# An encoder trunk in float32 on eight cores: shifted positions, plain float32 weights from one ring

## What was changed

Cores give positions 2 to 129 counted from the start of their chunk (core 0 also 0 and 1). The program computes 130 columns: its own chunk of 128 and the first two of the right neighbour's. In the gMLP these two depend only on themselves and on each other, and are mixed by a few small VectorE operations (`extB`, `vc`, `vn`). Layer 0 then needs 132 columns (`MIX`) instead of 258, the window is 768 instead of 832, and attention has 8 main units plus a halo of 4 queries for each head. Only K and V keep the three float32r products; V has tokens as the stationary side and 512 weight columns moving. All other weights are used as plain float32 from one ring of 17 pairs, of which 14 are taken up as K, V and attention finish with the memory below them. The down projections have weights stationary, into three banks. Five of 31 convolution taps go to GpSimd.

```diff
-WIN = 832
-OLD = 448
+OUT = OWN + 2
+LEFT = 8 * CHUNK
+WIN = 12 * CHUNK
+OLD = 7 * CHUNK
 NEW = WIN - OLD
-MIX = 2 * OWN + 2
+MIX = OUT + 2
...
-ND = 3
-NW = 6
-AHEAD = 5
+EARLY = 3
+FIRST_RING = T_OUT // 2 + 3
+SLOTS = 17
+HH_SLOTS, SPLIT_SLOTS, X_SLOTS = 6, 5, 3
...
+def slot_of(n):
+    return SLOTS - EARLY + n % EARLY if n < FIRST_RING else (n - FIRST_RING) % SLOTS
...
+            def load(n):
+                if FIRST_RING <= n < FIRST_RING + HH_SLOTS + SPLIT_SLOTS:
+                    sp.wait_ge(w_used, T_V + 4)
+                elif FIRST_RING <= n < FIRST_RING + HH_SLOTS + SPLIT_SLOTS + X_SLOTS:
+                    sp.wait_ge(pv_done, NPAIR)
+                elif n >= EARLY:
+                    before = max(i for i in range(n) if SLOT[i] == SLOT[n])
+                    if T_K // 2 <= before < T_OUT // 2:
+                        sp.wait_ge(w_lo, 2 * (before - T_K // 2) + 2)
+                    else:
+                        sp.wait_ge(w_used, last_tile(before) + 1)
+                sp.dma_start(ring[SLOT[n]][:], wstream[n]).then_inc(w_in[SLOT[n]], 16)
...
+            def plain(n, half, out, src, c0, c1, kwait=None, ks=range(KB)):
+                for k in ks:
+                    if kwait:
+                        kwait(k)
+                    mm = pe.matmul(out, weights(n, half, k), src[:, k, c0:c1], start=k == 0, stop=k == KB - 1)
+                return mm
...
             # K: 2 x 384 columns, three products (4 tiles)
+                        mm = passes(bank(b + half, 0, WIN // 2), (wh[p][:, ks], wl[p][:, ks]), (hh[:, k, c], hl[:, k, c]),
+                                    k == 0, k == KB - 1)
...
             # V: per block of 128 tokens, 512 columns, three products (4 tiles)
-                    for kk in range(4):
-                        mm = three(bank(4 * (q // 2) + i // 2, i % 2 * 256, i % 2 * 256 + 256), h, W, (ALLP, 4 * (q % 2) + kk, c),
...
+                    for kk in range(2):
+                        k, ks = 2 * q + kk, slice(kk * HALF, (kk + 1) * HALF)
+                        mm = passes(bank(2 + i % 2), (value_tokens(hh[:, k, :], i), value_tokens(hl[:, k, :], i)),
+                                    (wh[e][:, ks], wl[e][:, ks]), k == 0, k == KB - 1)
...
             # values: both heads of a pair, all 132 columns
+                for b in range(5):
+                    for r in range(2):
+                        rows, h = slice(HD * r, HD * r + HD), 2 * p + r
+                        pe.matmul(bank(4 + p, 0, MIX)[rows], vf[:, b, h * HD:(h + 1) * HD], pt[:, h, b, :], start=b == 0, stop=False)
...
             # feed-forward, both layers
-                        mm = three(bank(4 + m // 2, m % 2 * 256, m % 2 * 256 + 256), W, (hidh, hidl),
-                                   (ALLP, t % NW, slice(m * P, (m + 1) * P)), (ALLP, b % 2), first, last)
+                    for m in range(KB):
+                        last = b == FB - 1 and m in (2, 5, 7)
+                        mm = pe.matmul(down_bank(m), weights(pair, b % 2, m), hid[:, b % 2, :], start=b == 0 and m % 3 == 0, stop=last)
...
             # gMLP v: features first, then turned to tokens for the norm and the mixing
+                pe.transpose(bank(4 + b // 4, b % 4 * P, (b % 4 + 1) * P), vm[:, b, 0:P], ident[:]).then_inc(v_turn, 1)
...
-    return np.concatenate([r.results[c]["out"] for c in range(CORES)], 0)[None]
+    rows = [r.results[c]["out"][:, 2 if c else 0:OUT].T for c in range(CORES)]
+    return np.concatenate(rows, 0)[:S][None]
```

More of the change, by code:

```diff
@@ L40 @@
 BANDW = 640
-NREL = 320
 MASKED = -1e30
@@ L250, in program @@
-        tB = at("tB", r_acc, [P, GB, OWN + 2])
-        rstdB = at("rstdB", r_rstd, [P, WIN])
+        rstdN = place("rstdN", [P, MIX])
+        x = place("x", [P, KB, MIX])
+        r_hf = top[0]
+        hf = at("hf", r_hf, [P, KB, GLU])
+        hn = at("hn", r_hf, [P, KB, MIX])
+        hprob = at("hprob", r_hf, [P, WIN])
+        top[0] = r_hf + 4 * KB * GLU
+        r_k = top[0]
+        r_q = r_k + 4 * NPAIR * WIN
+        r_v = r_q + 4 * NPAIR * MIX
+        r_prob = r_v + 4 * 6 * HALF
@@ new lines, in program @@
+        r_bm = r_prob + 4 * 3 * BANDW
+        r_a = r_bm + 4 * 3 * BANDW
+        r_acc = r_a + 4 * CB * GLU
+        r_accp = r_acc + 4 * CB * MIX
+        r_ath = r_accp + 4 * CB * MIX
+        r_rstd = r_ath + 4 * NPAIR * MIX
+        r_hb = r_rstd + 4 * WIN
+        r_ring = (r_hb + 4 * WIN + 31) // 32 * 32
+        K = at("K", r_k, [P, NPAIR, WIN])
+        Q = at("Q", r_q, [P, NPAIR, MIX])
+        vf = at("vf", r_v, [P, 6, HALF])
+        sqk = at("sqk", r_v + 2048, [P, 2, WIN])
+        rk = at("rk", r_v + 2048 + 8 * WIN, [P, WIN])
@@ L272, in native @@
[L272 to L281, removed]
+        acc = at("acc", r_acc, [P, CB, MIX])
+        accp = at("accp", r_accp, [P, CB, MIX])
+        ath = at("ath", r_ath, [P, NPAIR, MIX])
@@ new lines, in program @@
+        tl = at("tl", r_ath, [P, GLU])
+        tg = at("tg", r_ath + 672, [P, GLU])
+        tp = at("tp", r_ath + 1344, [P, MIX])
+        rstdB = at("rstdB", r_rstd, [P, WIN])
+        hbm = at("hbm", r_hb, [P, WIN])
+        wspr = at("wspr", r_k, [P, GG, P])
+        wsum = at("wsum", r_k + 4096, [P, GG, P])
+        bspr = at("bspr", r_k + 8192, [P, GG, P])
+        sq = at("sq", r_hb, [P, 2, MIX])
+        ssum = at("ssum", r_hb + 1056, [P, MIX])
+        r_f = r_q
+        tG = at("tG", r_f, [P, 2, MIX])
@@ L656, in _ @@
                         pe.matmul(bank(7, 0, NEW), ones[:], ssum0[:, OLD:WIN], start=True, stop=True).then_inc(st_sum, 1)
-                    if t == T_GLU + 7:
-                        pe.wait_ge(n0_sum, 2 * (KB - 1))
-                        pe.matmul(bank(6, 0, OLD), ones[:], ssum0[:, 0:OLD], start=True, stop=True).then_inc(st_sum, 1)
-            def value_tokens(i):
-                return slice(0, P) if i == 0 else slice(64 + P * (i - 1), 64 + P * i)
+            for p in range(NPAIR):
+                t = T_Q + p
+                landed(t // 2)
+                pe.wait_ge(lin_out, 2 + p // 2)
+                pe.wait_ge(gate_out, 2 + p // 2)
+                plain(t // 2, t % 2, bank(2 + p, 0, MIX), hf, MIX0 - GLU0, GLU).then_inc(w_used, 1)
@@ new lines, in query_sums, with key_sums @@
+            def query_sums():
+                pe.wait_ge(q_sq, 1)
+                pe.wait_ge(rc_in, 1)
+                for half in range(2):
+                    mm = pe.matmul(bank(6 + half, 0, 2 * MIX), heads[:], sqk[:, 0, half * 2 * MIX:(half + 1) * 2 * MIX],
+                                   start=True, stop=True)
+                mm.then_inc(q_sum, 1)
+            def key_sums(p):
+                pe.wait_ge(k_sq, p + 1)
+                if p == 0:
+                    pe.wait_ge(q_ln, 1)
+                elif p < NPAIR - 1:
+                    pe.wait_ge(k_ln, p)
+                else:
+                    pe.wait_ge(k_raw, NPAIR)
+                for half in range(2):
+                    mm = pe.matmul(key_sum_banks(p)[:, half * HALF:half * HALF + WIN // 2], heads[:], sqk[:, (p + 1) % 2, half * (WIN // 2):(half + 1) * (WIN // 2)],
+                                   start=True, stop=True)
+                mm.then_inc(k_sum, 1)
@@ new lines, in _, with scores @@
+            old_sums()
+            key_block(0)
+            root_columns()
+            query_sums()
+            for p in range(1, NPAIR):
+                key_block(p)
+                key_sums(p - 1)
+            def scores(p):
+                pe.wait_ge(k_norm, p + 1)
+                if p == 0:
+                    pe.wait_ge(q_norm, 1)
+                    pe.wait_ge(k_raw, 3)
+                    pe.wait_ge(k_ln, NPAIR - 1)
+                else:
+                    pe.wait_ge(sc_max, 2 * p)
+                for half in range(2):
+                    for r in range(2):
+                        rows = slice(HD * r, HD * r + HD)
+                        mm = pe.matmul(PS[2 + r][:, half * HALF:half * HALF + BANDW // 2], Q[rows, p, 2:2 + P],
+                                       K[rows, p, half * (BANDW // 2):(half + 1) * (BANDW // 2)], start=True, stop=True)
+                mm.then_inc(sc_done, 1)
@@ new lines, in conv_var @@
+            def conv_var():
+                pe.wait_ge(ln_sq, 1)
+                for m in range(CB):
+                    mm = pe.matmul(bank(7, 0, MIX), ones[:], lnsq[:, m, :], start=m == 0, stop=m == CB - 1)
+                mm.then_inc(ln_var, 1)
+            for i in range(6):
+                if i == 0:
+                    pe.wait_ge(k_raw, 2)
+                elif i >= 2:
+                    pe.wait_ge(v_out, i - 1)
+                for q in range(4):
+                    if i == 0:
+                        pe.wait_ge(w_lo, NPAIR + q + 1)
+                    e = (NPAIR + q) % SPLIT_SLOTS
+                    for kk in range(2):
+                        k, ks = 2 * q + kk, slice(kk * HALF, (kk + 1) * HALF)
```

(184 more changed lines are left out.)

1612 lines of the change are left out of this document (593 added, 1019 removed).

## What the kernel has to compute

```python
D_MODEL, SEQ, DEPTH = 1024, 1024, 2       # layer 0 is even, layer 1 odd
CHUNK, N_LEFT_CHUNKS = 64, 8              # attention: own chunk and the 8 before it
GMLP_CHUNK, GMLP_WIDTH, D_FF = 128, 2048, 2816
CONV_TAPS, FFN_TAPS = 31, 3

def conv_attn_mixer(h, w_in, ...):        # layer 0
    a_lin, a_gate, q, k, v = split(h @ w_in)            # 5 x 512 columns
    a = causal_dwconv(a_lin * sigmoid(a_gate), conv_w, conv_b)       # 31 taps
    a = silu(layer_norm(a, conv_ln_g, conv_ln_b))
    o = chunked_rel_attention(rms_norm(q), rms_norm(k), v, rel_bias)
    return concatenate([a, o], -1) @ w_out

def gmlp_mixer(h, w_in, ...):             # layer 1
    u, v = split(gelu(h @ w_in))                        # 2 x 2048 columns
    v = layer_norm(v)
    sv = einsum('gts,bcsgd->bctgd', tril(w_sp), v) + b_sp   # mixes within 128 positions
    return (u * sv) @ w_out

def conv_ffn(h, w_gate, w_up, dw_w, dw_b, w_down):      # both layers
    g = causal_dwconv(h @ w_gate, dw_w, dw_b)           # 3 taps: needs 2 positions to the left
    return (silu(g) * (h @ w_up)) @ w_down

def reference(x, ...):
    for layer in range(DEPTH):
        x = x + mixer[layer](rms_norm(x, mix_norm_g[layer]), ...)
        x = x + conv_ffn(rms_norm(x, ffn_norm_g[layer]), ...)
    return x
```

## Where the time went without the edit

| What | Value |
|---|---|
| Times of three runs | 675.57, 684.72, 685.06 us (median 684.72) |
| Span of the profiled execution, slowest of 8 cores | 673.4 us (the cores: 666.2 to 673.4) |
| TensorE matmul busy | 642.4 us, 95% |
| TensorE weight load busy | 594.4 us, 88% |
| VectorE, ScalarE, GpSimd busy | 364.7, 286.6, 130.1 us |
| TensorE on the chain that ended last | 88% of the span |
| Moved by DMA | 121.42 MB, mean 180 GB/s |

### Profiler output for the unedited kernel

One profiled execution on the slowest core, in us unless ns is written; L12 is line 12 of the kernel. 1 busy time (PEld: TensorE's weight loads), 2 busy tenths in 40 slices (PEclk: granted clock), 3 DMA queues, 4 the chain that ended last, 5 costly groups with the idle time before them and its releaser, 6 DMA issues.

```text
span 673.4 us, 11393 instructions; the slowest of 8 cores (666.2 to 673.4 us)
## 1 busy us (share of the span) xinstructions
PE 642.4 (95%) x4621; PEld 594.4 (88%) x4621; DVE 364.7 (54%) x724; ACT 286.6 (43%) x494; POOL 130.1 (19%) x136
## 2 busy tenths in 40 slices
PE   3689999998799999999999999999999999999998
PEld 2688899997688999999999999978899998888885
DVE  3697888963547487655555555575134103222332
ACT  5735555324635476555555555577131212111111
POOL 0830000100000054644444432252000010000000
PEclk9989999998859999999999999999999999999999
DMA  8825313202223454755555579645458795887830
GB/s 249 288 91 163 124 63 101 85 1 59 63 75 122 127 208 160 250 184 176 181 180 180 183 244 334 226 134 182 184 203 289 250 304 187 329 283 284 321 113 32
DMA packets 21667, 121.42 MB, mean 180 GB/s; under 512 B 2272, under 2 KB 5600, under 8 KB 8432
## 3 DMA queue, kind: packets, MB, share of 16 engines
q1 hardware_dynamic: 21616, 120.70, 52.4%
HBM read 120.17 MB, written 0.52 MB: 179 GB/s over the span
## 4 chain that ended last, share of the span: by engine, by line
PE 88%; DVE 4%; ACT 3%; DMA 2%; issue 2%; POOL 1%; SPq 0%; POOLq 0%; DVEq 0%; ACTq 0%
PE ps L594 53%; PE ps L623 16%; PE ps L904 6%; PE ps L1035 4%; PE ps L835 3%; PE ps L813 2%; DMA raw<-wstream 2%; DVE wl L1353 1%; PE ps L1006 1%; ACT wh L1053 1%; POOL ssum L520 1%; DVE hlA L1378 1%; DVE hhA L1376 1%; PE ps L700 0%; PE ps L832 0%
## 5 line engine op out<-in xcount | busy, mean ns | idle before, releaser
L594 PE MATMUL ps<-hx,wh 128*128 128x258 f32 (+1 forms) x704 | 127.5, 283 | 0.0
L1053 ACT ACTIVATE wh<-raw 128x1024 fp32r<-128x1024 f32 x110 | 115.3, 1052 | 25.3 <-PE ps L594 19.0
L1353 DVE TENSOR_TENSOR wl<-raw,wh 128x1024 fp32r<-128x1024 f32 x83 | 109.9, 1326 | 21.8 <-ACT wh L1053 21.6
L594 PEld LDWEIGHTS ps<-hx,wh 128*128 128x128 f32 x704 | 108.4, 188 | 0.1
L594 PE MATMUL ps<-hx,wl 128*128 128x258 f32 (+1 forms) x352 | 99.0, 281 | 0.0
L498 POOL TENSOR_TENSOR wl<-raw,wh 128x1024 fp32r<-128x1024 f32 x27 | 65.2, 2415 | 120.6 <-ACT wh L1053 120.6
L623 PEld LDWEIGHTS ps<-hf,ring 128*128 128x128 f32 x704 | 81.6, 191 | 6.8 <-issue 6.7
L623 PE MATMUL ps<-hf,ring 128*128 128x130 f32 (+1 forms) x704 | 82.3, 275 | 0.0
L1282 ACT ACTIVATE tC<-tG,par 128x256 f32<-128x256 f32 (+1 forms) x44 | 24.1, 547 | 115.9 <-DVE tG L1584 115.9
L1584 DVE TENSOR_TENSOR tG<-ps,rstdN 128x258 f32<-128x258 f32 (+1 forms) x44 | 15.8, 360 | 100.5 <-PE ps L623 57.5
L594 PEld LDWEIGHTS ps<-hx,wl 128*128 128x128 f32 x352 | 66.9, 190 | 0.0
(11 more groups left out here) (220 smaller groups left out, 1278.2 us busy)
## 6 DMA issues: line engine op xcount, KB each, us to landing
raw<-wstream SPq DMA_DIRECT2D x68, 1024.0 KB, 5.8
ring<-wstream SPq DMA_DIRECT2D x28, 1024.0 KB, 8.4
ringd<-wstream SPq DMA_DIRECT2D x7, 1024.0 KB, 6.3
bm<-bias SPq DMA_DIRECT2D x16, 320.0 KB, 2.9
xold<-xw SPq DMA_DIRECT2D x2, 896.0 KB, 16.6
xnew<-xw SPq DMA_DIRECT2D x4, 384.0 KB, 8.0
x<-xw SPq DMA_DIRECT2D x8, 129.0 KB, 3.4
raw<-wstream SPq DMA_DIRECT2D x2, 512.0 KB, 8.0
```

Of the source, the lines that this page charges most:

```text
L594: mm = pe.matmul(out, a_, b_, start=first and i == 0, stop=last and i == 2)
L1053: act.activation(wh[:, t % NW, :], raw[:, t // 2 % ND, t % 2 * 1024:(t % 2 + 1) * 1024], ACT.Copy).then_inc(w_hi, 1)
L1353: dve.tensor_tensor(wl[:, t % NW, :], raw[:, t // 2 % ND, t % 2 * 1024:(t % 2 + 1) * 1024], wh[:, t % NW, :].bitcast(F32), ALU.subtract).t ...
```

## Measured

New time over old: 0.752, so faster.

| | Before | After |
|---|---|---|
| Median of the runs, us | 680.69 (4 runs) | 511.68 (4 runs) |
| Span of the profiled execution, us | 673.4 | 508.2 (its time: 510.14) |
| TensorE matmul busy, weight load busy | 642.4, 594.4 | 475.7, 455.2 |
| VectorE, ScalarE, GpSimd busy | 364.7, 286.6, 130.1 | 193.9, 132.9, 73.2 |
| DMA, mean | 180 GB/s | 233 GB/s |

The ratio of after to before is 0.752, with a 95% interval of 0.744 to 0.760: 25% faster, about 169 us.

What follows compares the result with a forecast made beforehand. TensorE was taken to bound the kernel (95% busy), through its time per tile. Span 673 - 67 - 12 + 4 - 74 = 524 us, 2 to 11 us more as time: 529 us forecast, range 510 to 553.

Steps and rivals of the forecast that it cites:

- The price of a tile: First feed-forward: 2.86 us a tile falls to the plain float32 price of 1.79; 66 tiles take 119 us, minus 67.
- The gMLP's v: 16 tiles at 1.8 us plus 16 transposes, some 33 us with a stall, against 46: minus 12.
- Feeding: Weights need 293 GB/s (0.52 MB per 1.79 us); with 17 pairs held at the start, 256 GB/s suffices to the end.
- a fall to 150 GB/s: Losing case: eight cores asking at once get only 150 GB/s, 690 us in all; slower was given 0.01.
- The rest of the stages: gMLP's u, its output and second feed-forward already run at the plain price: nothing gained, 4 us allowed for stalls.
- 4 us of new stalls: Allowance of 4 us for the small VectorE chain of the two extra positions.
- the front's idle time: Before the first feed-forward: 13 us for the first loads and 20 of idle, in a start near 176 us.
- attention stays the weak spot: In the front: attention's heads stay in a chain across VectorE and ScalarE; the clock was 0.67 there.
- The front's work: GLU and queries 25 us, K 31, V 31, transposes 7.5, scores, halo, values and sums some 32, output projection 16.
- the earlier start of the first feed-forward: The front shrinks from 250 us, so the first feed-forward starts near 176 us: minus 74.

## Review

### Why the prediction was nearly right, and where it missed

**The main cause.** TensorE has less to do: its matmuls were busy for 642.4 us before and 475.7 after, 166.7 us less, and the span is 165.2 us shorter. In the feed-forward two changes had to come together for that, half the columns and plain float32. A matmul over 128 weight columns costs at least 0.11 us, the same for 66, 130 and 196 moving float32r columns (gate and up in 5.28 to 5.31 us for 48). Three products pay this three times for each weight block, and hardly more at 256 columns (0.119 each). A plain float32 matmul is two instructions that cost by their columns: 0.222 us each at 264 columns, 0.112 at 130, where it meets the floor. The four combinations for a gate and up tile of the feed-forward:

| | 256 to 264 columns | 130 to 132 columns |
|---|---|---|
| Three float32r products | 5.7 us (before) | 5.31 us (three products put back from one resident tile) |
| Plain float32 | 7.09 us (columns doubled again) | 3.59 us (the change) |

So halving the columns is worth 0.4 us with three products and 3.5 us with plain float32; going to plain float32 costs 1.4 us at the old width and saves 1.7 us at the new. The gain needs both. With the columns doubled again in gate and up of the first feed-forward, the whole kernel took 586.1 us instead of 510.4. The split of the weights was no limit in the stage before: TensorE was busy for 186.3 of its 186.4 us. The Trainium skill, "TensorE: Matmul & The Clock Gate", section "LDWEIGHTS (loading the stationary operand)", gives the time of a weight load in ns as its columns divided by 1.2, and not by its rows. By it an estimate for 128 columns is 107 ns; the floor of 110 ns in the traces, all for 128 rows, agrees.

**The price of a tile was right.** The prediction took both prices from the trace of before, 2.86 us for a tile of three products and 1.79 us for a plain one, and 66 tiles of the first feed-forward as 67 us less; measured 67.8 by the chain of waits, 70.3 up to the stage's last matmul. The gMLP's v, forecast 12 us less, gave 13.3 by the first count, 10.8 by the second; the two stages together, 81.1 against 79 forecast. It had the two prices, but no reason for them, and said nothing of what either half of the change brings alone.

**Feeding was right.** It held that DMA would keep up with the 293 GB/s that TensorE asks for at the price of a plain tile, and called a fall to 150 GB/s the way to lose. The new kernel drew 335 GB/s with all eight cores at it. With 8 pairs in the ring instead of 17 it drew 294 GB/s and took 509.5 us: the ring's depth was not needed at this rate. The Trainium skill, "HBM Reference", section "Specifications (TRN2)", has about 358 GB/s for each core of a pair; the 335 seen, at a DMA share of 1.00, lie just below it.

**The rest of the stages.** The prediction allowed 4 us of new stalls behind the gMLP's v for the small VectorE chain of the two extra positions; the gMLP's u and mixing, its output and the second feed-forward differ by -1.9, 0.0 and +0.7 us. In u and mixing TensorE does wait 3.6 us more, for VectorE to take up the mixed values, but it has 5.5 us less to do (busy 35.8 before, 30.3 after), with no narrow matmuls for two positions any more. The forecast left out both that and the end: 7.0 us instead of 3.1 after the last matmul. The output now leaves in three stores of features by positions, which took 5.1 to 5.5 us from issue to landing, where the two of before took 2.0. That would be most of the 3.9 us; no run changed the stores alone.

**The step that failed is the front's idle time.** The prediction put the start of the first feed-forward at 176 us, from 142.5 us of TensorE's work, 13 us for the first loads and 20 of idle; it began at 163.4. The last two terms, 33 us in all, were mis-sized: TensorE idled 19.8 us there. They were more than the 25.6 us of the kernel before, without a reason given but that attention stays the weak spot. It did not: between the first V tile and the output projection TensorE idled 3.7 us, at full clock. Scores, exponentials and transposes now run between V's matmuls. With the same operations moved behind V the kernel took 521.5 us; TensorE idled 9.4 us in 29 there, and the clock was 0.77 in that stretch and 0.50 in the 7 us behind it. In the kernel before, attention was such a stage of its own, 69 us long at a clock of 0.80. The Trainium skill, "TensorE: Matmul & The Clock Gate", section "HAM oscillation — how this bites in real kernels", tells of a kernel whose TensorE waits for DMA between groups of matmuls and starts each group at half its clock. The trace agrees in the clock, with waits of at most 2.0 us on ScalarE and VectorE in place of the DMA.

**The front's work was right by luck.** In sum it was sized well (142.5 us forecast; busy 143.6), but its parts were not, and their errors cancel. GLU and queries took 31.8 us busy instead of 25, at a clock of 0.93 and paced by the inputs and weights as they came in. K and V took 33.6 and 33.4 instead of 31 each, the transposes 5.7 instead of 7.5, the output projection 14.6 instead of 16. That leaves about 24.5 us for scores, halo, values and sums, instead of 32, and the scores (5.4 us), the values (5.1) and the halo's scores (1.5) are so cheap because they use half or a quarter of the array and run side by side. Two instructions of the scores start 0.01 us apart and the next two 0.27 us later, and 0.27 us is what one of 320 columns would take on the full array at the 0.222 us measured for 264. The Trainium skill, "TensorEngine Tiling (Array Packing)", section "Key Properties", says that different tiles can load weights and multiply in parallel; these traces agree. With the order of the loops changed so that neighbours in the program use the same half, scores still ran two at a time, the values of a pair took 1.58 us instead of 1.18, as a part of them still overlapped, and the kernel's time did not change measurably.

**In total** 529 us was forecast, 511.7 measured. Of these 17, 12.8 are the earlier start of the first feed-forward (86.8 us less instead of 74). The others are 0.8 in it, 1.3 in the gMLP's v, 1.3 behind it (2.7 more instead of 4 more), and 1.5 between span and time, up to roundings.

**What stays open.** The four combinations were measured in gate and up of the first feed-forward only. The front, with 86.8 us more than half of the gain, is 81.0 us less work of TensorE and 5.8 us less idle time; no experiment splits the work into halved columns, halved attention and plain float32. Only the placing of attention in V was measured, at 11 us.

### What to carry to other kernels

Before choosing a number format, price a matmul by the larger of two numbers, a floor for each weight load and the cost of its moving columns. With 256 columns three float32r products beat plain float32, with 130 it is the other way, and a change that looks useless alone can pay once the width is right. Put a latency chain such as attention between matmuls of an independent stage; besides the idle time it saves the clock that the waits would cost. And count the columns that a core computes only for its neighbour's sake: moving the output window by two positions halved a layer here.

### What the runs showed of the hardware that was not expected

- A float32r matmul over 128x128 weights took 0.110 us at 66 and 196 columns (mean of the two), 0.111 at 130, and 0.119 at 256 to 258; at 512 it took 0.23. Each of the two instructions of a plain float32 one took 0.112 us at 130 and 0.222 at 264.
- Matmuls on parts of the array ran side by side: in the new kernel two with 64 rows and 320 columns every 0.27 us, two with 64 weight columns and 132 moving ones every 0.113 us, and four with 32 weight columns and 384 moving ones every 0.32 to 0.35 us. They did so too where the program had the matmuls of one half first and those of the other behind them: the second half's did not wait for all of the first's.
- Eight cores drew 333 to 338 GB/s each side by side in the first feed-forward, with no wait of TensorE for weights.
